# Moving three convolutions, the query products, two splits and the first turns within a mixer stage

### What is the reference?

```python
def _causal_conv_silu(x, w):
    ...
    y = xp[:, 0:s, :] * w[0]
    for j in range(1, CONV):
        y = y + xp[:, j:j + s, :] * w[j]
    return jax.nn.silu(y)

def _gated_delta(q, k, v, beta, g):
    ...
    L = jnp.exp(jnp.where(incl, gc[..., :, None] - gc[..., None, :], -jnp.inf))
    kb = k * beta[..., None]
    M = jnp.eye(CHUNK) + jnp.where(strict, jnp.einsum('...td,...sd->...ts', kb, k) * L, 0.0)
    u = lax.linalg.triangular_solve(M, v * beta[..., None], ...)
    w = lax.linalg.triangular_solve(M, kb * jnp.exp(gc)[..., None], ...)
    a_qk = jnp.einsum('...td,...sd->...ts', q, k) * L
    ...
```

### Which lines change?

Three convolutions (channels 12 to 14) go from before the solve into its steps 0 to 2, with the two activations behind them two steps later. The products of the queries with the keys go into steps 2 and 3, in PSUM bank 3, and their masking on VectorE into steps 3 and 4. `um` moves to a buffer of its own. The first two turns go from piece 15 to 17, the last two from 43 and 45 to 47 and 49. Two splits are placed about the key norms' square root, and those between the first solve matrices come one piece earlier or later.

```diff
-CM, UM, TM, QM = 14336, 16384, 18432, 20480
+CM, UM, TM, QM = 14336, 6144, 18432, 20480
...
-AT_TURN = (15, 15, 23, 23, 31, 33, 43, 45)
+AT_TURN = (17, 17, 23, 23, 31, 33, 47, 49)
+AT_QKEYS = (41, 43)
...
             def turn(n):
...
+                if n == 6:
+                    pe.wait_ge(qk_read, TT)
...
+            def query_keys(tt):
+                pe.wait_ge(copied, 6)
+                if tt:
+                    pe.wait_ge(qk_read, tt)
+                for h in range(BQH):
+                    q_at, k_at = h * T + tt * P, (BQH + h) * T + tt * P
+                    mm = nc.tensor.matmul(ps[:, 3, h * P:(h + 1) * P], qkt[:, k_at:k_at + P], qkt[:, q_at:q_at + P],
+                                          start=True, stop=True)
+                mm.then_inc(qk_sum, 1)
...
                     mm = nc.tensor.matmul(ps[:, 4 + tt, h * P:(h + 1) * P], qkt[:, k_at:k_at + P], qkt[:, k_at:k_at + P],
                                           start=True, stop=True)
-                    mm = nc.tensor.matmul(ps[:, 6 + tt, h * P:(h + 1) * P], qkt[:, k_at:k_at + P],
-                                          qkt[:, q_at:q_at + P], start=True, stop=True)
...
-                pe.wait_ge(n_ready, 4)
+                pe.wait_ge(n_ready, 2)
...
                     mm.then_inc(du_sum, 1)
+                    if p + 1 in AT_QKEYS:
+                        query_keys(AT_QKEYS.index(p + 1))
...
-                    if i in (0, 2):
+                    if i in (2, 4):
                         upto(AT_LEVELS + 2 * i + 1)
-                        convolved(6 + i // 2)
+                        convolved(5 + i // 2)
...
+            def by_product(dst, f, b):
+                two = half(dst, f).rearrange("p (h r s) -> p h r s", h=BQH, r=2)
+                return tt_(two, ps[:, b, :].rearrange("p (h s) -> p h s", h=BQH).unsqueeze(2).to_broadcast(
+                    [P, BQH, 2, P]), two, ALU.mult)
...
             v(ts_(small["ss"], small["ss"], EPS, None, ALU.add), ss_in)
+            upto(24)
             convolve(8)
+            upto(25)
             dve.wait_ge(ss_root, 1)
...
-                upto(25 + tt)
+                upto(26)
...
                 dve.wait_ge(kk_sum, f + 1)
-                for b, dst in ((4 + f, nm), (6 + f, am)):
-                    two = half(dst, f).rearrange("p (h r s) -> p h r s", h=BQH, r=2)
-                    v(tt_(two, ps[:, b, :].rearrange("p (h s) -> p h s", h=BQH).unsqueeze(2).to_broadcast(
-                        [P, BQH, 2, P]), two, ALU.mult), n_ready)
+                v(by_product(nm, f, 4 + f), n_ready)
...
                 v(tt_(m3(half(tm, f)), eye, m3(half(cm, f)), ALU.subtract), t_done)
-                convolve(12 + f)
+                upto(32 + f)
             for f in range(2):
                 dve.wait_ge(first_turned, f + 1)
-                dve.wait_ge(conv_pool, 3 + f)
-                if f == 1:
-                    j = 14
-                    dve.wait_ge(k.bank_free, drained(7))
...
                 v(tt_(m3(half(um, f)), eye, m3(wide(4 + 2 * f)), ALU.subtract), u_done)
                 level_mask(1, f)
-                upto(32 + f)
+                upto(34 + f)
...
                         level_mask(lv + 1, f)
+                    if i < 3:
+                        convolve(12 + i)
+                    if i in (3, 4):
+                        dve.wait_ge(qk_sum, i - 2)
+                        v(by_product(am, i - 3, 3), qk_read)
```

More of the change, by code:

```diff
@@ L1607, in second_mixers @@
          "gc_rows rows_read diffs exps small_exp values_scaled").split())
-    (kk_sum, n_ready, c_ready, q_sum, q_copied, du_sum, t_done, u_done, first_turned, u_turned) = (k.sem("gs_" + n) for n in (
-        "kk_sum n_ready c_ready q_sum q_copied du_sum t_done u_done c0_turned u_turned").split())
+    (kk_sum, n_ready, c_ready, q_sum, q_copied, du_sum, t_done, u_done, first_turned, u_turned, qk_sum, qk_read) = (k.sem("gs_" + n) for n in (
+        "kk_sum n_ready c_ready q_sum q_copied du_sum t_done u_done c0_turned u_turned qk_sum qk_read").split())
     (vn_sum, vn_ready, kd_ready, o_sum, s_sum, s_ready, ks_sum, r_ready, qs_sum, qs_read, o0_out, o1_out) = (
@@ L1713, in _ @@
                 for h in range(BQH):
-                    q_at, k_at = h * T + tt * P, (BQH + h) * T + tt * P
+                    k_at = (BQH + h) * T + tt * P
                     mm = nc.tensor.matmul(ps[:, 4 + tt, h * P:(h + 1) * P], qkt[:, k_at:k_at + P], qkt[:, k_at:k_at + P],
                                           start=True, stop=True)
-                    mm = nc.tensor.matmul(ps[:, 6 + tt, h * P:(h + 1) * P], qkt[:, k_at:k_at + P],
-                                          qkt[:, q_at:q_at + P], start=True, stop=True)
                 mm.then_inc(kk_sum, 1)
```

### What did one profiled run look like?

One profiled execution on the slowest core, in us unless ns is written; L12 is line 12 of the kernel. 1 busy time (PEld: TensorE's weight loads), 2 busy tenths in 40 slices (PEclk: granted clock), 3 DMA queues, 4 the chain that ended last, 5 costly groups with the idle time before them and its releaser, 6 DMA issues.

```text
span 3108.1 us, 60020 instructions
## 1 busy us (share of the span) xinstructions
PE 2992.7 (96%) x23698; PEld 2467.4 (79%) x23698; DVE 2148.8 (69%) x3051; ACT 1700.5 (55%) x2241; POOL 38.1 (1%) x37
## 2 busy tenths in 40 slices
PE   8898999999997889999999899999999999999998
PEld 7877999999997889989899787777777777777654
DVE  7976444555656855756599997777777777777655
ACT  6643344666644533644444585445656666566686
POOL 1000000000000200000000000000000000000000
PEclk9898999999998999999999999999999999999999
DMA  6255565444473433536555426565665656656564
GB/s 226 69 204 182 167 188 174 152 150 143 136 237 116 134 104 116 165 111 201 185 175 177 143 84 200 190 198 185 195 203 187 200 191 197 195 188 201 193 203 151
DMA packets 143961, 529.87 MB, mean 170 GB/s; under 512 B 16993, under 2 KB 17761, under 8 KB 142049
## 3 DMA queue, kind: packets, MB, share of 16 engines
q1 hardware_dynamic: 141120, 515.57, 51.5%
q10 hardware_dynamic: 2592, 10.68, 0.9%
HBM read 521.99 MB, written 4.19 MB: 169 GB/s over the span
## 4 chain that ended last, share of the span: by engine, by line
PE 37%; DVE 11%; DMA 2%; issue 1%; ACT 1%; DVEq 0%; SPq 0%; ACTq 0%
PE ps L2647 21%; PE ps L2576 16%; DVE mem L236 3%; DVE mem L2938 2%; DMA mem<-experts 1%; DVE mem L2941 1%; DVE mem L2421 1%; DVE mem L2422 1%; DVE mem L2928 0%; DVE mem L2424 0%; ACT rounded L230 0%; DVE mem L2423 0%; DMA mem<-weights 0%; DVE mem L2420 0%; DVE mem L2898 0%
## 5 line engine op out<-in xcount | busy, mean ns | idle before, releaser
L236 DVE TENSOR_TENSOR mem<-mem,rounded 128x1024 bf16<-128x1024 f32 x952 | 1157.9, 1226 | 703.1 <-ACT rounded L230 688.3
L230 ACT CAST rounded<-mem 128x1024 fp32r<-128x1024 f32 x952 | 991.2, 1045 | 942.7 <-PE ps L263 302.2
L263 PE MATMUL ps<-rounded 128*128 128x256 f32 x3328 | 470.4, 290 | 14.8 <-DVE mem L236 13.4
L263 PE MATMUL ps<-rounded,mem 128*128 128x256 bf16 x3328 | 439.7, 277 | 0.9 <-DVE mem L2374 0.5
L263 PEld LDWEIGHTS ps<-rounded 128*128 128x128 f32 x3328 | 419.0, 192 | 19.1 <-issue 14.1
L263 PE MATMUL ps<-mem,rounded 128*128 128x256 bf16 x3328 | 424.1, 274 | 8.4 <-DVE mem L236 8.4
L263 PEld LDWEIGHTS ps<-rounded,mem 128*128 128x128 bf16 x3328 | 313.1, 97 | 61.1 <-issue 1.9
L263 PEld LDWEIGHTS ps<-mem,rounded 128*128 128x128 bf16 x3328 | 317.1, 98 | 53.5 <-DVE mem L236 8.0
L2647 PE MATMUL ps<-rounded 128*128 128x512 f32 x1024 | 336.2, 442 | 2.6 <-DVE mem L2985 2.1
L2647 PE MATMUL ps<-mem,rounded 128*128 128x512 bf16 x1024 | 308.2, 383 | 0.0
L2967 DVE TENSOR_TENSOR mem<-mem,ps 128x512 f32<-128x512 f32 x392 | 268.3, 685 | 52.0 <-PE ps L2647 43.1
(11 more groups left out here) (433 smaller groups left out, 2626.5 us busy)
## 6 DMA issues: line engine op xcount, KB each, us to landing
mem<-experts SPq DMA_DIRECT2D x512, 512.0 KB, 4.2
mem<-weights SPq DMA_DIRECT2D x440, 512.0 KB, 3.7
mem<-x_t SPq DMA_DIRECT2D x4, 512.0 KB, 10.3
mem<-x_rows SPq DMA_DIRECT2D x1, 2048.0 KB, 10.4
mem<-cmp_w_k ACTq DMA_DIRECT2D x4, 512.0 KB, 6.0
mem<-cmp_w_v ACTq DMA_DIRECT2D x4, 512.0 KB, 5.0
h_rows<-mem SPq DMA_DIRECT2D x1, 2048.0 KB, 7.3
mem<-h_rows ACTq DMA_DIRECT2D x1, 2048.0 KB, 8.5
```

The lines of the kernel that those rows point to most:

```text
L230: self.nc.scalar.copy(self.parts(c % SLOTS)[0], self.raw(c % RAW)).then_inc(self.high_done, 1)
L236: self.nc.vector.tensor_tensor(wl, self.raw(c % RAW), wh.bitcast(F32), ALU.subtract).then_inc(self.low_done, 1)
L263: mm = self.nc.tensor.matmul(self.ps[:, bank, half * 256:half * 256 + 256], a, b, start=(part == 0 and n == 0), stop=(part == PIECES - 1 a ...
```

### How long did it take before?

| what | number |
|---|---|
| time, median of 3 runs | 3104.77 us (3104.65 to 3109.35) |
| profiled execution: time, span | 3109.85 us, 3108.1 us |
| TensorE busy over the span | 2992.7 us (96%) |
| VectorE, ScalarE, GpSimd busy | 69%, 55%, 1% |
| granted TensorE clock in 1060-1070, 1070-1080, 1090-1100, 1100-1110, 1130-1160 us | 0.83, 1.00, 0.73, 0.92, 1.00 |
| TensorE busy in 1090-1110 and in 1130-1160 | 12.61 of 20 us, 30.00 of 30 us |
| one weight piece on TensorE | starts at 1036.98 and 1039.64: 2.66 us |
| one weight transfer, issue to landing | 3.7 us, median |
| one convolution on VectorE | 0.35 us and three together 1.52 us |
| VectorE before the last convolution | 2.17 us idle, ended by GpSimd |
| products of the keys and the queries with the keys | 1071.93 to 1075.5 us |

### Did it help?

Run time stayed within half a per cent, down by 0.19%.

The changed kernel takes 3101.95 us, the kernel before beside it 3106.99 us (medians of 18 runs each, 5.0 us apart). The ratio of the runs is 0.9981, with a 95% interval of 0.9974 to 0.9989: about 5.9 us faster (3.4 to 8.1 us). The time lies in the predicted range and the direction was the one forecast. The gain of 0.19% falls just inside the band of 0.2%, which had a chance of 0.34 where more than 0.2% had 0.58; its interval (0.11% to 0.26%) reaches to both sides of that border.

The account below looks back on a forecast made before the run. TensorE was taken as the bound, running weight pieces of about 2.66 us back to back. About 16 us saved, less about 1.7 moved, about 5 new wait and some 2 slow clock: net about 7.5, so 3097 us, range 3089 to 3105.

Parts of the forecast that it names:

- the band of 0.2%: Whole kernel's time: within 0.2% of the kernel before, chance 0.34; faster by over 0.2% 0.58, slower 0.08.
- The saving up to the second product of the solve's first step: Before and into the solve: less VectorE work, earlier splits, 3.7 and 5.0 us waits and slow products gone; about 16 us.
- the loss by the first turns: First turns: their 4.2 us wait goes, but the sigmoid waits until about 1028, VectorE splits later; about 2 us lost.
- the earlier splits about the key norms: About the key norms, ahead of the solve: win back the first turns' loss of about 2 us, within the 16.
- The new wait at the second query product: In the solve: waits for VectorE, 4 x 1.22, to read the first; about 5 us, and some 2 us slow clock.
- The net: Whole change: about 16 us saved, less what is given back at the query products; about 7.5 us.
- only moved: Query products, from ahead of the solve into it: their time is given back, about 1.7 us in all.
- The way to the other side: In the solve: VectorE's lag lasts, both 3.7 us waits stay with slow products (about 12 us), time 3109; no own chance.

### Why was the prediction right in its direction and missed sizes?

The main cause of the measured gain is that three convolutions, with the wait for GpSimd that stood before one of them, left VectorE's queue ahead of the solve, and the splits of two weight pieces took their place. With these alone put back the kernel took 1.0024 times the time before (1.0013 to 1.0034) instead of 0.9981. The stage, from the first product of the summed gates to the start of the last second product of the solve, took 231.1 us then, instead of 219.1 with the whole change and 223.4 before it. Whether the convolutions or the places of the two splits weigh more was not taken apart. The way from the cause to TensorE is long. With the convolutions put back, VectorE's late splits hold the weight buffers, the transfers start late, ScalarE sits 6.59 us for weights ahead of its copy in the solve's first step, and TensorE 4.9 us for that copy.

Point by point:

- The saving up to the second product of the solve's first step was put at about 16 us. From the first product of the summed gates to the end of that product, the traces have 1115.4 - 1001.0 = 114.4 us before and 1100.6 - 1000.6 = 100.0 us after: 14.4 us. The mechanism was right; the term was 1.6 us too large. What failed in it is the loss by the first turns, which was put at 2 us and was to be won back by the earlier splits about the key norms. The turn of the normed keys started 63.36 us into the stage before and 64.41 us after. With the first turns alone put back it started at 60.76 us, and with the earlier splits alone put back at 66.38 us. So the splits won back 2.0 us there, about as was said, but the turns had lost 3.6 us.
- The loss by the first turns had the cause foreseen. The sigmoid came 5.2 us later in the stage (at 1022.08 - 1000.97 = 21.1 us before, 1026.83 - 1000.56 = 26.3 us after), VectorE idled 4.18 us for it, and TensorE paid by 2.0 us at a split. The 3.0 us wait at the next turns is not the sigmoid's: with the sigmoid alone put ahead of the two casts it stayed at 2.93 us, and the stage took 214.0 us. With the first turns alone put back the stage took 214.1 us, against 219.1 us. The loss as those runs have it, about 5 us of stage, is more than the 2 us that the prediction allowed; the times of both runs (0.9971 and 0.9974) overlap the changed kernel's, so that by time alone it isn't told from nothing.
- That a late instruction holds up whatever stands behind it on its engine carries all of this. The Trainium skill, PSUM — Partial Sum Buffer, section "Engine vs sequencer instructions", states that the queues of ScalarE, VectorE and GpSimd are strictly first in, first out; the trace agrees, as the sigmoid of 0.22 us, whose input had long been there, came 5.2 us late behind a cast that waited 2.66 us for weights.
- The new wait at the second query product was put at about 5 us with some 2 us of slow clock. It measured 5.13 us. From the start of the solve product ahead of it to the next one the trace has 1142.22 - 1128.65 = 13.57 us; in the run with that query product one step later the same stretch, without it, took 4.52 us, and the product added 0.89 us where it then stood. So wait and slow clock cost 13.57 - 4.52 - 0.89 = 8.2 us, 1.2 us more than was said. The stage of that run bears it out: 210.3 us, 8.8 us less. Its time, 0.9962 (0.9949 to 0.9976), points the same way but just overlaps the changed kernel's.
- The net was put at 7.5 us. In the stage it is 14.4, less 8.2, less the two query products that were only moved (2 x 0.89), which is 4.4 us; measured 4.3. By the times it is 5.9 us (3.4 to 8.1). Both misses pull the same way. Of the 5.0 us by which the median of 3101.95 us lies above the 3097 us that were named, however, 2.2 us are the base: the kernel before took 3104.77 us in the three runs that the forecast started from, and 3106.99 us in the 18 beside the changed kernel.
- The way to the other side, that VectorE's lag lasts into the solve, did not come: once the convolutions were out, VectorE caught up ahead of it. The first solve product started 93.5 us into the stage (100.2 before) and waited for no split.
- What the prediction took as only moved, the query products, was a loss as a whole: put back beside the key products they made the kernel 0.9958 (0.9944 to 0.9972), with a stage of 211.2 us. The gains and losses don't add up to the whole, as each was taken out of the changed kernel alone. No run joins two of these repairs. The new places of `um` and of the last two turns were not taken back alone either; TensorE waits at neither of those turns.

The earlier splits about the key norms stay open in size: without them the stage is 1.0 us longer, no more than traces differ by chance, and the time 0.9989 (0.9980 to 0.9998) overlaps.

### What carries over to other kernels?

When work is moved off the path, look at what the same engine has queued behind its new place, and who waits for that: here a product that wrote a bank still to be read waited for four queued VectorE instructions, 5.13 us, and one step later for none. When a consumer is moved back to shorten its wait, what stood behind it in the queues moves back too: here the wait of 4.2 us at the first turns went, but a 0.22 us sigmoid left behind two casts made the stage 5 us longer than it is without the move (219.1 against 214.1 us in the traces). Where weights stream through few buffers, a late split can be paid twice, once at the split and once at whatever stands behind the next cast: with the convolutions put back that was 1.99 us and 4.90 us.

### What did the runs show of the hardware?

The length of a wait alone did not say whether the granted clock fell. In the changed kernel, after the 2.92 us wait for the scaled keys, 16 records took 1.97 us, where 16 records of the solve take 1.95 us at a granted clock of 1.00; after the 1.96 us wait for a split near 1032 us, 8 records took 1.93 us where 8 like them took 1.08 us ahead of the wait. The granted clock was 0.91 over 1020 to 1040 us and 1.00 over 1060 to 1080 us:

```profile
1031.80 1.57 PE L263 MATMUL ps<-rounded 128*128 128x256 f32 x8 [1.96 <-DVE mem L236]
...
1033.17 1.93 PE L263 MATMUL ps<-rounded,mem 128*128 128x256 bf16 x8
...
1064.97 1.97 PE L1720 MATMUL ps<-mem 128*128 128x128 f32 x16 [2.92 <-DVE mem L2215]
...
1020.00:1040.00 20.00, 17.59 (x138) 0.91 0.35 106
...
1060.00:1080.00 20.00, 16.38 (x143) 1.00 0.37 113
```

The last two lines are stretches of the changed kernel: length, TensorE's busy us and records, the clock, the share of the transfers and GB/s. The mean of 0.91 is a mixture of the two levels, 1.2 and 2.4 GHz, as records at both paces stand in that stretch.

In the changed kernel a split beside GpSimd's convolution took 1.63 us near 1062 us, and the three steps of a convolution on VectorE 2.17 us near 1066 us, where they took 1.23 and 1.52 without it. GpSimd was held up as well:

```profile
1027.03 0.72 POOL L2075 TENSOR_TENSOR mem<-mem 128x253 f32<-128x253 f32 x1
...
1027.82 2.29 DVE L2194 TENSOR_TENSOR mem<-mem 128x2048 f32<-128x2048 f32 x1
1027.83 2.75 POOL L2074 TENSOR_TENSOR mem<-mem 128x254 f32<-128x254 f32 x1
```

These rows of the changed kernel's timeline show a GpSimd product that began just behind a VectorE product of 2.29 us and lasted 2.75 us, ending 0.47 us behind it. A product of the same shape at 1092.49 us, beside a VectorE instruction that reads one input from SBUF and one from PSUM, took 0.61 us. The Trainium skill, SBUF — State Buffer, section "Summary: rules for kernel authors", states that where a VectorE instruction has two SBUF inputs and GpSimd reads SBUF, the second one to issue waits until the first is done; this row agrees.
